# Storing the S5 convolution kernels once instead of eight times, and copying the router's tokens ahead of the first weight splits

### Which function is being tuned?

```python
x = layer_norm(ALPHA * x + mixer_ab(x, ...))     # windowed attention and spatial gating
x = layer_norm(ALPHA * x + swiglu(x, ...))       # dense, D_FF = 2816
# mixer_c: S5, 64 channel groups of 16, 64 complex states, both directions
_, states = lax.associative_scan(_ssm_combine, (a, bu), reverse=reverse, axis=1)
y = y + jnp.einsum('gcp,bsgp->bsgc', cmat, states).real
y = gelu(y);  mixed = (y @ w_val) * sigmoid(y @ w_gate)
x = layer_norm(ALPHA * x + mixed)
# MoE: top 2 of 8 experts, each a SwiGLU
logits = t @ router_w
top_val, top_idx = lax.top_k(logits, 2)
out = out + combine[:, e:e + 1] * swiglu(t, w_gate[e], w_up[e], w_down[e])
```

### Which lines change?

`kext`, 15 blocks of 16 columns in each of 128 partitions (960 bytes), used to be written to DRAM in eight shifted copies, so that `Tb` was laid out ready in `t_d` (4096 bytes in a row for each partition and k). Now it is written once, and eight loads, each for 16 partitions of `Tb`, pick the shifted windows of 128 columns (512 bytes). The store also waits for VectorE's centre block explicitly. In the router, ScalarE copies the transposed tokens ahead of the first two high parts of expert 1, and VectorE computes the first two low parts after the routing instead of before it.

```diff
-        t_d = dram("t_d", (KT, P, 8 * P))
+        k_d = dram("k_d", (KT, P, (2 * L - 1) * CG))
...
-            sp.dma_start(Tb.rearrange("z k g n -> z k (g n)"), t_d.rearrange("k z n -> z k n")).then_inc(s["t_in"], 16)
+            for j in range(L):
+                at = (L - 1 - j) * CG
+                sp.dma_start(Tb[j * CG:(j + 1) * CG].rearrange("c k g n -> c (k g) n"),
+                             k_d.rearrange("k (g c) m -> c (k g) m", c=CG)[:, :, at:at + P]).then_inc(s["t_in"], 16)
...
             def store_t(k):
                 sp.wait_ge(s["kext_sb"], 2 * k + 2)
-                for j in range(L):
-
-                    dst = t_d[k, j * CG:(j + 1) * CG].rearrange("c (g n) -> g c n", g=8)
-                    sp.dma_start(dst, kext[:, L - 1 - j:2 * L - 1 - j, :]).then_inc(s["t_out"], 16)
+                sp.wait_ge(s["s5_kx"], k + 1)
+                sp.dma_start(k_d[k], kext.rearrange("z l c -> z (l c)")).then_inc(s["t_out"], 16)
...
-            pe.wait_ge(s["t_in"], 16)
+            pe.wait_ge(s["t_in"], 16 * L)
...
+            copy_xT(3)
             for j in range(2):
                 split_hi(act, NCH, j, (MOE_ITEM0 + j) % R, uses(1, j))
-            copy_xT(3)
...
-            for j in range(2):
-                split_lo(dve, NCH, j, (MOE_ITEM0 + j) % R)
-
             lg, mx8 = rt[:, :, 8:16], rt[:, :, 16:24]
...
             dve.sem_inc(s["route_ok"], 1)
+            for j in range(2):
+                split_lo(dve, NCH, j, (MOE_ITEM0 + j) % R)
```

More of the change, by code:

```diff
@@ L443, in _ @@
             sp.wait_ge(s["w1_out"], 16 * KT)
-            sp.wait_ge(s["t_out"], 16 * L * KT)
+            sp.wait_ge(s["t_out"], 16 * KT)
             def load_expert(turn, e, items):
@@ L546, in _ @@
             pool.wait_ge(s["w2_out"], 16 * KT)
-            pool.wait_ge(s["t_out"], 16 * L * KT)
+            pool.wait_ge(s["t_out"], 16 * KT)
             pool.wait_ge(s["ffn_tile"], MT)
@@ L1184, in kext_out @@
                 if k:
-                    act.wait_ge(s["t_out"], 16 * L * k)
+                    act.wait_ge(s["t_out"], 16 * k)
                 act.copy(kext[:, 0:L - 1].rearrange("z l c -> z (l c)"), ps[:, 6, P:2 * P - CG]).then_inc(s["kext_sb"], 1)
@@ L1711, in kext_centre @@
                 if k:
-                    dve.wait_ge(s["t_out"], 16 * L * k)
+                    dve.wait_ge(s["t_out"], 16 * k)
                 tt(kext[:, L - 1], ps[:, 6, 0:CG], Dd[:, k], ADD)
```

### What did one profiled run look like?

How to read it: one execution, slowest core, us unless ns; L and a number is a source line. 1 busy time by engine, 2 the same in 40 slices (tenths; PEclk the granted TensorE clock), 3 DMA queues, 4 the chain that set the end, 5 groups by cost and what they waited for, 6 DMA issues and landing times.

```text
span 1342.0 us, 18230 instructions
## 1 busy us (share of the span) xinstructions
PE 1210.0 (90%) x6604; PEld 963.8 (72%) x6604; DVE 1115.0 (83%) x1127; ACT 753.2 (56%) x752; POOL 160.5 (12%) x174
## 2 busy tenths in 40 slices
PE   7986699989557695899999999999999999999993
PEld 4453577768457585788888888888888888888782
DVE  8788989987548746698898898898998898989986
ACT  1450334343123444577777777777777777777762
POOL 0046400000060003730000000000000000000010
PEclk9988799999766696999999999999999999999997
DMA  8375888899697755499999999999999999999940
GB/s 304 109 271 177 251 307 297 281 331 311 195 370 310 308 199 208 159 389 377 378 379 379 367 372 363 384 381 364 389 379 356 388 379 361 377 384 377 407 182 33
DMA packets 77243, 420.35 MB, mean 313 GB/s; under 512 B 9224, under 2 KB 22280, under 8 KB 31624
## 3 DMA queue, kind: packets, MB, share of 16 engines
q1 hardware_dynamic: 68248, 378.78, 73.1%
q0 software_dynamic: 8944, 40.90, 9.2%
HBM read 388.72 MB, written 30.93 MB: 313 GB/s over the span
## 4 chain that ended last, share of the span: by engine, by line
PE 68%; DVE 21%; DMA 5%; issue 3%; ACT 2%; SPq 1%; DVEq 0%; ACTq 0%
PE ps L637 20%; PE ps L639 19%; PE ps L638 19%; DVE mem L1412 8%; PE ps L790 3%; DVE ffn_wl L1667 2%; DMA mem<-in_s_bt 2%; PE ps L656 1%; DVE res L1419 1%; DMA mem<-in_ffn_w 1%; DVE x_tok L1419 1%; DVE sg L1412 1%; PE ps L999 1%; SPq L412 1%; DVE ln_s L1412 1%
## 5 line engine op out<-in xcount | busy, mean ns | idle before, releaser
L726 DVE TENSOR_TENSOR wl<-mem,wh 128x2048 fp32r<-128x2048 f32 x266 | 609.2, 2293 | 88.3 <-ACT wh L696 86.9
L696 ACT CAST wh<-mem 128x2048 fp32r<-128x2048 f32 x266 | 508.8, 1913 | 124.3 <-PE ps L639 123.2
L637 PE MATMUL ps<-wh,xl 128*128 128x512 f32 x712 | 286.1, 402 | 2.2 <-DVE xl L1673 2.2
L639 PE MATMUL ps<-wh,xh 128*128 128x512 f32 x712 | 278.5, 391 | 0.0
L638 PE MATMUL ps<-wl,xh 128*128 128x512 f32 x712 | 278.2, 391 | 0.0
L639 PEld LDWEIGHTS ps<-wh,xh 128*128 128x128 f32 x712 | 134.0, 188 | 28.8
L637 PEld LDWEIGHTS ps<-wh,xl 128*128 128x128 f32 x712 | 134.2, 188 | 28.3 <-DVE xl L1673 2.6
L638 PEld LDWEIGHTS ps<-wl,xh 128*128 128x128 f32 x712 | 134.4, 189 | 25.5
L637 PE MATMUL ps<-wh,hTl 128*128 128x512 f32 x352 | 138.5, 393 | 0.6
L639 PE MATMUL ps<-wh,hTh 128*128 128x512 f32 x352 | 137.5, 391 | 0.0
L638 PE MATMUL ps<-wl,hTh 128*128 128x512 f32 x352 | 137.1, 389 | 0.0
(11 more groups left out here) (266 smaller groups left out, 1520.1 us busy)
## 6 DMA issues: line engine op xcount, KB each, us to landing
mem<-in_moe_w SPq DMA_DIRECT2D x266, 1024.0 KB, 7.8
mem<-in_ffn_w SPq DMA_DIRECT2D x33, 1024.0 KB, 7.3
w_d<-mem SPq DMA_DIRECT2D x8, 1152.0 KB, 6.7
mem<-w_d SPq DMA_DIRECT2D x8, 1152.0 KB, 7.2
w_d<-mem POOLq DMA_DIRECT2D x8, 1024.0 KB, 7.0
mem<-w_d SPq DMA_DIRECT2D x8, 1024.0 KB, 9.0
mem<-in_glu_w SPq DMA_DIRECT2D x8, 1024.0 KB, 12.5
mem<-in_s_bt POOLq DMA_DIRECT2D x7, 1024.0 KB, 9.4
```

The source lines that it names most:

```text
L637: pe.matmul(o, ll, rh, start=start, stop=False)
L639: return pe.matmul(o, lh, rh, start=False, stop=stop)
L696: act.copy(wh[:, j, :], ring[:, slot, :]).then_inc(s["gu_hi" if j < 2 else "dn_hi"], 1)
L726: dve.tensor_tensor(wl[:, j, :], ring[:, slot, :], wh[:, j, :].bitcast(F32), ALU.subtract).then_inc(s["gu_lo" if j < 2 else "dn_lo"], 1)
```

### How long did it take before?

| what | value |
|---|---|
| time, median of 3 (range) | 1345.67 us (1336.53 to 1347.58) |
| profiled execution | 1343.78 us, span 1342.0 us |
| busy over the span | PE 90%, DVE 83%, ACT 56%, POOL 12% |
| feed-forward stage, 200 to 260 us | DVE busy 19.3 to 19.4 of every 20 us |
| the same, 340 to 360 us | DVE busy 9.4 of 20 us, DMA share 0.62 |
| stores to `t_d` | 64 of 64 KB, SyncE's queue, issued from 179.4 to 317.0 us |
| load of `Tb` | one of 4096 KB, issued at 372.4, landed 27.4 us later |
| DMA share, 380:390, 390:400, 400:410, 410:420, 430:450 us | 1.00, 0.92, 0.10, 0.98, 1.00 to 1.02 |
| PE, 400 to 420 us | busy all the time at granted clock 0.50 (w1 products, then those with `Tb`) |
| first and last product with w2 | 427.9 and 458.9 us |
| experts, 546 to 1320 us | PE busy 767.9 of 774 us, granted clock 1.00 |

### What happened to the run time?

Change in run time: +0.85%.

The changed kernel takes 1357.47 us (median of 15 runs, 1349.56 to 1361.59), the kernel before 1346.34 us (15 runs beside them, 1336.53 to 1352.77). The ratio is 1.0085, 95% interval 1.0062 to 1.0109: slower by some 11 us. The profiled execution has a span of 1357.8 us against 1342.0, which is 15.8 us more.

What follows compares the result with a forecast made beforehand. The prediction took VectorE to bound the feed-forward stage and PE the experts. From 1345.7 us it took 7 off for feed-forward, added 3 for S5 and took 3 off for the router: 1339 us, range 1327 to 1350.

Steps and rivals of the forecast that it cites:

- the load as 8192 small pieces of some 70 ns, 36 us of all engines, landing near 420 to 426 us: S5 stage: loading Tb in 512-byte pieces takes some 36 us of all engines instead of 10, landing 20 to 26 us later.
- the scan hides the late load, so the loss is 3 us: S5 stage: PE's wait for the scan until 427.9 and 452 hides most of Tb's lateness; later w2 loads lose 3 us.
- 7 us back in the feed-forward stage: Feed-forward stage: fewer stores return the 3.0 us t_d wait, about a third of in_s_bt's 10.6, and a little from weights.
- 3 us in the router: Router: first-tile copies leave 3.70 us earlier and low parts run beside the gather on PE, so about 3 us is kept.

### Why was the prediction wrong?

The forecast was 1339 us and a small gain; the kernel takes 1357.47 us against 1346.34, slower by 0.85%.

**The main cause.** The convolution matrix is now loaded by eight DMAs, each of which fills only 16 of the 128 SBUF partitions. While they run, the DMA engines' busy share is 1.25 and they move 98 to 103 GB/s, where in the same stretches of the kernel before they moved 368 to 406.
That the narrow destination does it, and not the 512-byte pieces, is shown by two kernels that kept the eight stored copies and differed in how the load was cut. Loaded for 16 partitions at a time in pieces of 4096 bytes, the S5 stage took 85.6 us, with three halts, and the kernel 1363.98 us. Loaded for all 128 partitions in pieces of 512 bytes, the stage took 70.6 us, without a halt, and the kernel 1352.03 us. With the old single load of 4 MB, the router's new order staying, these were 70.5 us and 1349.05 us.

In the kernel before, each such packet was there 3.6 to 6.2 us before TensorE would need it, by an estimate from its even pace. A kernel whose eight loads waited until all of w1 had landed halted all the same. What holds the instruction packets back is less direct: in the first halt the packet itself took 2.1 us, but it began only 4.4 us into the halt. That it stood behind the narrow load's packets follows from the kernels with and without that load; no record shows it waiting.

The halts reach the end of the stage through buffers: the last w2 load and the GLU weights behind it wait for the last product with w1, so the GLU loads went out at 437.12 us instead of 418.85, ScalarE's split of the first of them began at 446.93 instead of 427.00, and TensorE resumed the products with the scanned states at 451.24 instead of 431.66.

The Trainium skill's page "SBUF — State Buffer", section "Door 1: The DMA port swizzle", says that a DMA's rate depends on how many of 16 ports its partitions reach, and gives 4 ports and about 104 to 109 GB/s for partitions 0 to 15. The 98 to 103 GB/s here are close to it. By the Trainium skill's page "Runtime: NRT & Kernel Launch", section "Instruction fetch mechanics", an engine's instructions are refilled by its own DMA queue in blocks of 16 KiB, 256 instructions, and crossing a block is "mostly hidden". The spacing of the halts agrees with the 256. Hidden it was in the kernel before and in those that loaded 128 partitions at a time; in the four with the narrow load it was not.

**Step: the load as 8192 small pieces of some 70 ns, 36 us of all engines, landing near 420 to 426 us.** This term was too small. By the packet records a piece took 99 ns of one engine in the changed kernel, which for 8192 pieces is 51 us of all engines, and the last piece landed at 432.4 us. Pieces of the same size for 128 partitions took 31 ns. The 70 ns were worked out from a stretch of stores mixed with other traffic and laid to the pieces' size, so that they lie between the two is luck. What decided was missing: the destination had shrunk from 128 partitions to 16.

**Step: the scan hides the late load, so the loss is 3 us.** This failed, and it is the step that turned the sign. It asked only when the matrix itself is needed. The products with it were indeed never the bound: the matrix had landed at 432.4 us, and they started at 436.66, 0.25 us after the start of the last product with w1. The same step put the products with the matrix at 17 us. They took 4.8 us before and 5.0 us in the changed kernel, so their length was misread, and with it their end near 440 us; that the changed kernel's ended at 442 us is luck, as the halts ahead of them made up for it.

**Step: 7 us back in the feed-forward stage.** Over-sized. The wait on the stores fell from 3.0 to 0.3 us, that on the loads of in_s_bt from 10.6 to 8.0, and the stage ended 1.8 us earlier. VectorE's wait on ScalarE grew by 2.0 us beside them, from 3.2 to 5.2. The fall of the stores' wait does not hold from trace to trace: in two other kernels that store once it was 2.7 and 2.5 us. Even the 1.8 us is less than the spread between traces: the first product with w1 started at 390.1, 391.8, 395.1 and 399.7 us in the kernels that store once, and at 391.9, 397.2, 397.9 and 398.0 us in those that store eight copies.

**Step: 3 us in the router.** The stretch bears it out in every trace. From the first GLU product to expert 1 it took 83.3 and 82.4 us with the old order and 78.4 to 80.3 us with the new. ScalarE's copies of the first tile run ahead of the 3.70 us of casts, and VectorE's low parts run beside the gather. The times are less clear. With the new order alone the kernel took 1349.05 us against 1344.05, a ratio of 1.0033 with an interval of 0.9995 to 1.0070; with the old order put back into the changed kernel it took 1362.80 us, ratio 1.0151, against 1.0085. The one speaks for no gain, the other for 9 us, and runs of one kernel spread by 8 to 19 us, so what it is worth in the end stays open.

### What carries over to other kernels?

When a load is cut up differently, look first at how many SBUF partitions each DMA fills, and only then at the length of its pieces. Here DMAs into 16 partitions moved 98 to 122 GB/s in pieces of 512 and of 4096 bytes, where the traffic of the kernel before had moved 368 to 406, and 512-byte pieces over 128 partitions caused no halt. A slow load that nobody waits for is not free: here it delayed the instruction fetch of unrolled code and the loads queued behind it. Idle time put down to "issue" that returns every 256 instructions of an engine is the mark of it, and the packets of the instruction queue confirm it when one ends just before each resumption.

### What did the runs show of the hardware that was not expected?

- TensorE stood idle in halts of 2.61 to 7.83 us, 127 or 128 matmuls apart, in all four kernels that loaded 16 partitions at a time beside unrolled code. Each of the 15 halts ended 1.3 to 2.1 us after the end of a 16 KB instruction packet.
- In the changed kernel the DMA engines' busy share rose to 1.25 while they moved 98 GB/s, so a full share says nothing of bytes. With 4096-byte pieces into 16 partitions it was 1.03 at 122 GB/s.
- Issuing 64 DMAs of 64 KB took SyncE 50.41 us, 0.79 us each, where 64 stores of that size had been hidden in the feed-forward stage. With the loads spread over all partitions but issued that way (the matrix's blocks in mirrored order, its sizes the same), the halts were gone (27.52 us for the w1 products), and the kernel still took 1354.13 us, because the w2 and GLU loads behind them were issued at 430.63 us and later and ScalarE waited 20.0 us for the first GLU weight.
